# Embedding matmuls in the second expert quad, router logits by rows, and a ring slot refilled in two halves

**Profiler page.** How to read it: one execution, slowest core, us unless ns; L and a number is a source line. 1 busy time by engine, 2 the same in 40 slices (tenths; PEclk the granted TensorE clock), 3 DMA queues, 4 the chain that set the end, 5 groups by cost and what they waited for, 6 DMA issues and landing times.

```text
span 583.6 us, 6436 instructions
## 1 busy us (share of the span) xinstructions
PE 440.1 (75%) x2711; PEld 217.7 (37%) x2711; DVE 85.4 (15%) x245; ACT 74.4 (13%) x197; POOL 21.3 (4%) x42
## 2 busy tenths in 40 slices
PE   9999999998946864487448754875475596778993
PEld 8886544542512331123112411231124141444551
DVE  2005341520100110011001000100013010011116
ACT  4001142620001000000000000000000000021116
POOL 0108001000000000000000000000000000000000
PEclk9999999999967886878787778777886887899998
DMA  8999959789999999999999999999999999999941
GB/s 318 407 311 354 414 218 357 286 298 411 431 424 428 428 428 429 427 427 426 431 427 429 427 428 428 430 430 428 427 427 427 426 428 428 376 360 361 361 163 72
DMA packets 43225, 223.75 MB, mean 383 GB/s; under 512 B 4432, under 2 KB 21504, under 8 KB 32576
## 3 DMA queue, kind: packets, MB, share of 16 engines
q1 hardware_dynamic: 41472, 217.80, 91.9%
q0 software_dynamic: 1568, 5.52, 2.6%
q10 hardware_dynamic: 160, 0.07, 0.0%
HBM read 222.32 MB, written 1.06 MB: 383 GB/s over the span
## 4 chain that ended last, share of the span: by engine, by line
DMA 48%; PE 45%; SPq 2%; issue 2%; DVE 1%; ACT 1%; DVEq 0%; ACTq 0%
DMA ring<-in_w_down 20%; DMA ring<-in_w_up 19%; PE psum L1312 11%; DMA ring<-in_w_gate 9%; PE psum L1072 7%; PE psum L1292 5%; PE psum L1127 5%; PE psum L1437 3%; PE psum L1076 2%; PE psum L1265 2%; PE psum L1051 1%; PE psum L1392 1%; SPq L369 1%; PE psum L1220 1%; PE psum L1489 1%
## 5 line engine op out<-in xcount | busy, mean ns | idle before, releaser
L1312 PE MATMUL psum<-ring,bias_area 128*32 128x512 f32 x896 | 127.9, 727 | 93.6 <-DMA ring<-in_w_down 41.3
L1312 PEld LDWEIGHTS psum<-ring,bias_area 128*32 128x32 f32 x896 | 33.3, 129 | 168.9 <-issue 168.0
L1072 PE MATMUL psum<-hT,ring 128*128 128x256 f32 x192 | 42.1, 380 | 0.0
L1265 PEld LDWEIGHTS psum<-pool_area,h_sb 128*128 128x128 f32 x256 | 34.8, 216 | 19.1 <-issue 17.7
L1265 PE MATMUL psum<-pool_area,h_sb 128*128 128x128 f32 x256 | 36.5, 303 | 6.8 <-issue 6.2
L1437 PE MATMUL psum<-ring,bias_area 128*32 128x512 f32 x256 | 33.0, 674 | 10.4 <-DMA ring<-in_w_up 6.3
L1072 PEld LDWEIGHTS psum<-hT,ring 128*128 128x128 f32 x192 | 36.3, 190 | 5.4 <-issue 0.4
L1489 PE MATMUL psum<-ring,bias_area 128*128 128x512 f32 (+1 forms) x80 | 30.6, 517 | 0.4 <-ACT bias_area L575 0.4
L1127 PE MATMUL psum<-ring,hT 128*128 128x512 f32 x64 | 29.5, 599 | 0.0
L1392 PE MATMUL psum<-qk_area,pool_area 128*128 128x512 f32 x48 | 22.0, 601 | 5.4 <-DVE qk_area L928 5.4
L1292 PE MATMUL psum<-ring,bias_area 128*32 128x512 f32 x208 | 24.1, 595 | 0.7 <-ACT bias_area L546 0.7
(11 more groups left out here) (199 smaller groups left out, 319.7 us busy)
## 6 DMA issues: line engine op xcount, KB each, us to landing
ring<-in_w_down SPq DMA_DIRECT2D x32, 2048.0 KB, 17.8
ring<-in_w_gate SPq DMA_DIRECT2D x31, 2048.0 KB, 18.9
ring<-in_w_up SPq DMA_DIRECT2D x30, 2048.0 KB, 19.4
ring<-in_w_in SPq DMA_DIRECT2D x3, 2048.0 KB, 18.2
ring<-in_w_out SPq DMA_DIRECT2D x2, 2048.0 KB, 10.0
ring<-in_w_ple_gate SPq DMA_DIRECT2D x4, 1024.0 KB, 14.4
x_sb<-in_x SPq DMA_DIRECT2D x2, 512.0 KB, 4.4
ring<-in_w_in SPq DMA_DIRECT2D x1, 1024.0 KB, 8.8
```

What stands on the lines that cost most here:

```text
L1072: return pe.matmul(psum[:, chunk_bank[m], half:half + SEQ], w[c // 2][:, c % 2, P * m:P * m + P], hT[:, c, :], start=(c == 0 and m % 2 == ...
L1265: last = pe.matmul(psum[:, bank, P * (c % 4):P * (c % 4) + P], eighths(h_sb, t, c), select[:, t, :, :], start=(t == 0), stop=(t == 1))
L1312: last = pe.matmul(psum[SLOTS * e:SLOTS * e + SLOTS, bank, :], lhsT[:, SLOTS * e:SLOTS * e + SLOTS], slots[e][:, lo:lo + 512], start=start ...
```

**Old kernel.**

| what | value |
| --- | --- |
| time, median of 3 (lowest to highest) | 585.8 us (585.38 to 586.04) |
| profiled execution, its own time | 585.7 us |
| its span in the profile | 583.6 us |
| TensorE busy, mean granted clock | 440.1 us (75%), 0.876 |
| VectorE, ScalarE, GpSimd busy | 85.4, 74.4, 21.3 us |
| moved by DMA | 223.75 MB, mean 383 GB/s |
| chain that ended last | DMA 48%, PE 45% |

**Computes.**

```python
def hier_moe(h, w_r1, b_r1, w_r2, b_r2, w_gate, w_up, w_down):   # 4 groups x 8 experts, 1024 -> 512 -> 1024
    logits1 = h @ w_r1 + b_r1                                    # 4 groups, the best one is taken
    logits2 = einsum('td,gde->tge', h, w_r2) + b_r2              # 8 experts in it, the best two are taken
    ...
    for g in range(4):                                           # all 32 experts' weights are read
        a, u = einsum('td,edf->tef', h, w_gate[g]), einsum('td,edf->tef', h, w_up[g])
        hid = silu(a) * u * gates[:, g, :, None]
        y = y + einsum('tef,efd->td', hid, w_down[g])
    return y

x = x + concat(attention, pooling) @ w_out
x = x + hier_moe(rms_norm(x, g_ffn), ...)
gate = sigmoid(rms_norm(x, g_ple) @ w_ple_gate)
x = x + (p @ w_ple_proj) * gate          # p is 256 x 256, w_ple_proj 256 x 1024: the "embedding"
return rms_norm(x, g_final)
```

**Patch.**

- The embedding (transposes of p, eight matmuls, ScalarE's copies) moves from the routing chain into the second quad, behind its up matmuls; w_ple_proj is loaded by the GpSimd queue after the first quad, no longer before it. p is loaded in two parts, after the last attention matmul and after the ranks.
- The logits are computed token by row (16 matmuls with 40 columns, one accumulation for each tile) and no longer transposed, copied and multiplied with a stacking matrix.
- VectorE turns out both halves of the second tile, and takes one sum of squares from ScalarE.
- 14 filler matmuls stand between the logits and the ranks, and 2 behind the ranks, where embedding matmuls stood.
- Of unit 11, experts 0 and 1 are loaded early into free buffers; experts 2 and 3 go into unit 0's slot in two halves, the first as soon as unit 0's first matmuls are done.
- Two pieces of unit 2 and one of unit 11 are issued ahead of unit 10's load, another piece by the GpSimd queue.

The core of the diff:

```diff
 EARLY = (4, 2, 6)
+HALF_EARLY, HALF = 11, 2
 FIRST_EXPERT_UNIT = W_IN_UNITS + W_OUT_UNITS - len(EARLY)
...
-        w_ple_sb = bias_area[:, :].rearrange("p (c n) -> p c n", c=2)
+        w_ple_sb = pool_area[:, 768:2816].rearrange("p (c n) -> p c n", c=2)
...
-        pT = attn_area[:, 1536:2048].rearrange("p (c t) -> p c t", c=2)
-        p_sb = h_sb[:, 0, 512:1024].rearrange("p (t n) -> p t n", t=TILES)
+        pT = x_sb[:, 0, 512:1024].rearrange("p (c t) -> p c t", c=2)
+        p_sb = [attn_area[:, 2048:2304], consts[:, C_FLIP:C_FLIP + 2 * P]]
+        square_dump = bias_area[:, 0:512]
+        square_dump_vec = bias_area[:, 512:1024]
...
+        def load_half_early(queue, e):
+
+            queue.dma_start(half_early_place[e], w_down[0, HALF_EARLY % 4][:, e, :]).then_inc(half_early_in, 16)
...
+                    if stage == "first" and u == HALF_EARLY:
+                        sp.dma_start(expert_unit(position % RING)[:, HALF:, 512:], w_down[quad0 + q, part][:, HALF:, 512:]
+                                     ).then_inc(arrived[position % RING], 16)
+                    elif comes_by_part(stage, q, kind):
...
-            load_step(0, 0, slot_in, ring_free, 0, in_ring[:RING], "first")
-
+            load_step(0, 0, slot_in, ring_free, 0, in_ring[:RING - 1], "first")
+            sp.wait_ge(attn_ps, HEADS // 2)
+            load_early(sp, 1, (0, 1), second_early_in)
+            load_half_early(sp, 0)
+            load_step(0, 0, slot_in, ring_free, 0, in_ring[RING - 1:RING], "first")
             for t in range(TILES):
                 sp.wait_ge(summed, 2 * t + 2)
                 load_early(sp, 2, (t,), third_early_in_sp)
-            sp.wait_ge(squared, squares(1, 1) + 2)
-            load_early(sp, 1, (0,), second_early_in)
-            sp.wait_ge(logitsT_ps, 1)
+            sp.wait_ge(logits_ps, TILES)
             load_early(sp, 1, (2,), second_early_in)
-            sp.wait_ge(ple_ps, 2 * TILES)
-            load_early(sp, 1, (1, 3), second_early_in)
+            load_half_early(sp, 1)
+            sp.wait_ge(first_strips, 1)
+            sp.dma_start(expert_unit(ring_position(HALF_EARLY, True) % RING)[:, HALF:, 0:512],
+                         w_down[0, HALF_EARLY % 4][:, HALF:, 0:512]).then_inc(half_slot_in, 16)
             load_step(0, 0, slot_in, ring_free, 0, in_ring[RING:], "first")
...
+            def embedded_out():
+
+                act.wait_ge(pT_ps, 1)
+                act.copy(pT, psum[:, 6, :].rearrange("p (c t) -> p c t", c=2)).then_inc(pT_sb, 1)
+                for t in range(TILES):
+                    for half in range(2):
+                        act.wait_ge(ple_ps, 2 * t + half + 1)
+                        act.copy(ple[t][:, 512 * half:512 * half + 512], psum[:, 6 + half, :]).then_inc(ple_sb, 1)
             act.wait_ge(later_gains_in, 32)
-            for t in range(TILES):
-                square(1, 0, t, half_of(h_sb, 0, t), summed, 2)
-                turned_out(1, t, 4 + 2 * t, hT, 0)
+            square(1, 0, 0, half_of(h_sb, 0, 0), summed, 2)
+            turned_out(1, 0, 4, hT, 0)
+            square(1, 0, 1, half_of(h_sb, 0, 1), summed, 2)
+            square(1, 1, 0, half_of(h_sb, 1, 0), summed, 4)
             root_of(1, 0)
-            for half in range(2):
-                square(1, 1, half, half_of(h_sb, 1, half), summed, 4)
             root_of(1, 1)
             load_table(ACT.Exp)
...
+                        embedded_out()
...
-            pool.dma_start(p_sb, p_dram).then_inc(p_in, 16)
...
             load_early(pool, 0, (2, 3), first_early_in)
-            pool.dma_start(w_ple_sb, w_ple).then_inc(w_ple_in, 16)
+            load_early(pool, 1, (3,), second_early_in_pool)
             load_early(pool, 2, (2, 3), third_early_in)
+            pool.wait_ge(attn_ps, HEADS // 2)
+            pool.dma_start(p_sb[0], p_dram[0]).then_inc(p_in, 16)
+            pool.wait_ge(rank_ps, 2)
+            pool.dma_start(p_sb[1], p_dram[1]).then_inc(p_in, 16)
             pool.wait_ge(main_s["scattered"], 2)
             pool.dma_start(g_final_row, a["g_final"].rearrange("(o n) -> o n", o=1)).then_inc(gain_row_in, 16)
+            pool.dma_start(w_ple_sb, w_ple).then_inc(w_ple_in, 16)
...
             base_of(1, 0)
             dve.wait_ge(later_gains_in, 32)
-            for t in range(TILES):
-                turned_out(1, t, 5 + 2 * t, hT, 1)
-            base_of(1, 1)
+            turned_out(1, 0, 5, hT, 1)
+            dve.wait_ge(summed, 2 * TILES)
+            done(dve.tensor_tensor_reduce(square_dump_vec, half_of(h_sb, 1, 1), half_of(h_sb, 1, 1), 1.0, 0.0, ALU.mult,
+                                          ALU.add, sum_sq[:, sum_column(1, 1, 1):sum_column(1, 1, 1) + 1]))
+            dve.tensor_scalar(base[:, 3:4], sum_sq[:, sum_column(1, 1, 1):sum_column(1, 1, 1) + 1], 1.0 / D, EPS,
+                              ALU.mult, ALU.add).then_inc(based, 1)
+            for half in (1, 0):
+                turned_out(1, 1, 6 + half, hT, half)
...
-            dve.wait_ge(logitsT_ps, 1)
-            dve.tensor_copy(logitsT, psum[0:LOGIT_ROWS, 6, 0:SEQ]).then_inc(logitsT_sb, 1)
-            dve.wait_ge(logits_ps, 1)
+            dve.wait_ge(router_ready, 3 + GROUPS)
             for t in range(TILES):
+                dve.wait_ge(logits_ps, t + 1)
                 last = dve.scalar_tensor_tensor(out=logits[:, t, 0:LOGIT_COLS],
-                                                in0=psum[:, 7, 64 * t:64 * t + LOGIT_COLS],
+                                                in0=psum[:, 5 - t, 0:LOGIT_COLS],
...
             pe.wait_ge(attnT_sb, 3)
             mix(2, 0, False, False)
-            pe.wait_ge(p_in, 16)
-            pe.wait_ge(probs_sb, HEADS)
-            for c in range(2):
-                for t in range(TILES):
-                    last = pe.transpose(psum[:, 6, SEQ * c + P * t:SEQ * c + P * t + P],
-                                        p_sb[:, t, c * P:(c + 1) * P], ident)
-            last.then_inc(pT_ps, 1)
             pe.wait_ge(attnT_sb, 4)
             mix(3, 0, False, True)
             mix(2, 1, False, False)
             mix(3, 1, False, True)
             for t in range(TILES):
-                if t:
-                    pe.wait_ge(pT_sb, 1)
-                    pe.wait_ge(attnT_sb, 4)
                 turn(1, t, h_sb)
-            def embed(t, half, c):
-
-                last = pe.matmul(psum[:, 2 * t + half, :], pT[:, c, t * P:(t + 1) * P],
-                                 w_ple_sb[:, c, 512 * half:512 * half + 512], start=(c == 0), stop=(c == 1))
-                if c == 1:
-                    last.then_inc(ple_ps, 1)
-
-            pe.wait_ge(w_ple_in, 16)
-            embed(0, 0, 0)
-            pe.wait_ge(router_ready, 5 + GROUPS)
-            pe.wait_ge(turned_act, 4)
-            pe.wait_ge(turned_vec, 4)
-
-            for c in range(4):
-                for part in range(2):
-                    last = pe.matmul(psum[SECOND_HALF * part:SECOND_HALF * part + GROUPS + EXPERTS, 6, 0:SEQ],
-                                     router[:, 4 * part + c, :], hT[:, 4 * part + c, :],
-                                     start=(c == 0), stop=(c == 3), skip_group_check=True)
-            last.then_inc(logitsT_ps, 1)
-            embed(0, 0, 1)
-            pe.wait_ge(logitsT_sb, 1)
-            for t in range(TILES):
-                last = pe.matmul(psum[:, 7, 64 * t:64 * t + LOGIT_COLS], logitsT[:, t * P:(t + 1) * P],
-                                 stacked, start=True, stop=True)
+            pe.wait_ge(router_ready, 3 + GROUPS)
+
+            def logits_of(t, c, start, stop):
+
+                return pe.matmul(psum[:, 5 - t, 0:LOGIT_COLS], hT[:, c, t * P:(t + 1) * P], router[:, c, :],
+                                 start=start, stop=stop)
+
+            pe.wait_ge(turned_act, TILES + 1)
+            pe.wait_ge(turned_vec, TILES + 1)
+            for c in range(8):
+                last = logits_of(0, c, c == 0, c == 7)
             last.then_inc(logits_ps, 1)
-            embed(0, 1, 0)
-            embed(0, 1, 1)
-            embed(1, 0, 0)
-            embed(1, 0, 1)
-            embed(1, 1, 0)
+            for half in (1, 0):
+                pe.wait_ge(turned_vec, TILES + (2 if half else 3))
+                for c in range(4 * half, 4 * half + 4):
+                    last = logits_of(1, c, c == 4, c == 3)
+            last.then_inc(logits_ps, 1)
+            stay_warm(0, 14)
             pe.wait_ge(chosen, 1)
             taken = small[:, 6, :, :]
             pe.matmul(psum[:, 7, 0:64], earlier, taken, start=True, stop=False, skip_group_check=True)
             pe.matmul(psum[:, 4, 0:32], ones, taken[:, 0, :], start=True, stop=False, skip_group_check=True)
             pe.matmul(psum[:, 4, 0:32], ones, taken[:, 1, :], start=False, stop=True, skip_group_check=True
                       ).then_inc(rank_ps, 1)
-            embed(1, 1, 1)
+            stay_warm(0, 2)
+
+            def embed():
+
+                pe.wait_ge(p_in, 16 * TILES)
```

(95 more changed lines are left out.)

**Forecast.** DMA was taken to bound the kernel from about 122 to 560 us. A routing chain 2.5 to 3 us shorter, against 2.45 us for w_ple_proj, left a 0.1 to 0.5 us gain: 585.4 us, range 583.4 to 586.6.

**Outcome.** Change in run time: +0.24%.

The changed kernel took 587.36 us (median of 10 runs, 586.93 to 588.39) against 585.84 us before (10 runs, 585.30 to 586.48). The ratio is 1.0024, 95% interval 1.0016 to 1.0032: slower by about 1.4 us. Timed a second time, it took 587.07 us against 585.95 us, ratio 1.0018 (1.0008 to 1.0027). The profiled execution took 587.36 us; its span is 585.3 us where 583.6 us stood.

What follows compares the result with a forecast made beforehand.

Steps and rivals of the forecast that it cites:

- The stream of weights from about 122 us to 560 us sets the end: Long middle of the kernel: DMA engines never idle, 428 GB/s, so the end moves by what the change does to loads.
- The megabyte joins the saturated stream and costs 2.45 us: Load of w_ple_proj: leaves the time with holes for the saturated stream, 1.05 MB at 428 GB/s, 2.45 us.
- The early pieces of unit 11 do not offset it: Before the saturated stream: unit 11 comes partly early, but unit 12's release by TensorE sets where the stream begins.
- the 2.4 us that the prediction held open: Start of the stream: if unit 12 were less bound than read, the buffered megabyte would add up to 2.4 us.
- The routing chain gets 2.5 to 3 us shorter: Routing chain ahead of unit 12's load: logits 2.2 us earlier plus 0.3 us at the gather, together some 2.5 to 3 us.
- The transposes of p were worth the 0.4 us: Routing chain: the transposes of p leave it, 0.4 us, included in the 2.2 us for the logits.
- the embedding matmul ahead of the gather: End of the routing chain: the last embedding matmul ends after the selection matrix is ready; moving it gives back 0.3 us.
- The third: Logits by rows in the routing chain: at VectorE about 109.3 us, not 111.49; 2.2 us earlier including the transposes' 0.4.
- The upper end, 3 us: Routing chain: top of the estimated gain of some 2.5 to 3 us.
- TensorE work in the second quad costs nothing: Long DMA-saturated middle: TensorE is busy for only 131 of 200 us, so its work there costs nothing.
- The strongest way to slower: Routing chain gains only 1.2 us, logits waiting for VectorE's added square and copies; 2.45 us paid in full, 587.0 us.
- A chance of 0.14: Whole kernel: the predicted chance of being slower by over 0.2%.

**Why the prediction was wrong.**

The main cause of the loss is the load of w_ple_proj. Its 1 MB was issued at 87 us, where the DMA engines had idle time to spare (busy for 0.14 of 80 to 85 us and 0.51 of 85 to 90 us), and the change moved it to 150 us, into the long stream of weight loads in which they have none. There it costs its whole transfer. With that load alone added to the kernel before, the kernel took 588.58 us against 585.95 us (2.6 us slower); with it left out of the changed kernel, that took 583.74 us against 587.36 us, and the stream was 2.4 us shorter. What the routing chain gained did not pay for it: the stream started 1.1 and 1.4 us earlier in two executions, or 1.8 us in both when counted from TensorE's first projection matmul.

- **The stream of weights from about 122 us to 560 us sets the end, and what counts is when it starts and what it carries.** Right. The DMA engines moved 427 GB/s from 200 to 400 us after, 428 before, and in the first profile the growth of the span is the sum of start (1.12 us earlier), length (2.48 us longer) and tail (0.34 us longer).
- **The megabyte joins the saturated stream and costs 2.45 us.** Right, in mechanism and size: 2.40 us with the load taken away, 2.41 us with it added to the kernel before.
- **The early pieces of unit 11 do not offset it, since TensorE releases unit 12.** Right. With unit 11 loaded whole again the profiled span was 585.4 us against 585.3 us; the hole at 125 to 130 us closed and that at 115 to 120 us grew. Nor did the buffered megabyte give the 2.4 us that the prediction held open.
- **The routing chain gets 2.5 to 3 us shorter.** This is the step that failed; it is the mis-sized term of the sum. Unit 12's load, the first of the second quad, which the chain releases, came 1.12 and 1.43 us earlier in the two profiles of the changed kernel. Some of that is chance: the first microseconds were longer in these two executions than in the one before. Counted from the first projection matmul (7.82 us before, 8.47 and 8.18 us after) the gain is 1.77 and 1.79 us. Two of its three parts held. The transposes of p were worth the 0.4 us (the residual addition of the second tile came 0.43 us earlier, counted so), and the embedding matmul ahead of the gather 0.34 us against 0.3. The third did not: the forecast gave the logits 1.8 us beyond those 0.4, and they gave 1.1 us, as the first step of the choice of experts shows (111.95 us before, 111.06 us after, of which 0.65 us is the first microseconds).

  What the forecast missed there is TensorE's time. The logits by rows are 16 float32 matmuls, 32 records in the trace, in 3.66 us, where there had been 8 matmuls, 16 records, in 1.92 us. The prediction counted VectorE's copies (0.69 us each, which held: two in 1.28 us) and named no price for the matmuls beside them. These are small, but not short: 0.114 us a record with 40 moving columns, where the fillers, with the same 128 stationary columns and 128 moving ones, take 0.120 us. The old ones, with 256 moving columns, took 0.120 us each as well; they had only 36 stationary columns and wrote by turns into two halves of the output, while records with 128 stationary and 256 moving columns take 0.22 us here (192 in 42.1 us, in the kernel before), all at a granted clock of 1.00. So the new form needs twice as many records and no cheaper ones. VectorE had turned out the last half at 108.65 us, and the matmuls ended at 110.73 us, two microseconds later, without a pause in between.

  The upper end, 3 us, had no term of its own beyond the 2.5.
- **TensorE work in the second quad costs nothing.** Right as far as the runs can tell. Without the load of w_ple_proj, but with the embedding's work there, the stream was as long as before (427.05 against 426.97 us). Without the work, but with the load, it was 429.16 us, and the kernel took 586.51 us; four executions with both had 429.45 to 429.99 us. That leaves at most some tenths of a us, and two executions of one kernel differ by 0.37 us. The prediction's reason was incomplete all the same. It compared busy shares over 200 us, not the slack of the single hand-over: with load and work the third quad's up loads were issued at 207.5 and 205.7 us, and at 202.2 or 202.3 us when one of the two was left out.
- **The strongest way to slower: a chain that gains only 1.2 us, with the 2.45 us paid in full, 587.0 us.** The time came out like this, 587.36 and 587.07 us, and in part by luck. The logits did come late, though for TensorE's matmuls and not for VectorE's copies. But the chain's own gain was 1.8 us, and with it this sum gives 586.5 us; the rest came from elsewhere (below). A chance of 0.14 was too low for it all the same: the sum set a fixed price of 2.45 us against an estimate barely larger, so that a small error in the estimate turned the sign.

The change does contain a true gain, and it is the chain's: with 14 more filler matmuls in the chain the gather came 2.3 us later and so did unit 12's load, while with unit 11 loaded whole again the load came as early as with it split. No run took the new logits, the moved transposes or the moved embedding matmul back alone; their shares are read from the trace.

The Trainium skill, page "TensorE: Matmul & The Clock Gate", section "LDWEIGHTS (loading the stationary operand)", says that a weight load takes a time that goes with its columns, about P / 1.2 ns, whatever the rows; for 128 columns that is an estimate of 107 ns. The trace agrees in the pace: the 32 weight loads beside the new logits took 3.65 us together, one every 114 ns. A single load lasts longer there than the estimate, 0.19 us with 128 columns and 0.11 us with 36, and neighbours overlap. The old form had the router's 36 columns as the stationary operand, the one that is loaded as weights; the new one has 128 columns of the activations. That its matmuls are paced by their weight loads is a reading of these numbers, which no run tested.

What stays open is the size of the loss. The times differ by 1.1 and 1.5 us. Counted from the first projection matmul, the spans of the two profiles of the changed kernel are both 1.1 us longer than before. The load costs 2.4 us and the chain gives back 1.8 us, which makes 0.6; the other 0.4 to 0.5 us lie in a stream that is 0.1 and 0.4 us longer than the load explains and in what follows the stream, 0.3 and 0.1 us. The embedding's work beside the load may have a part in it, but one kernel's executions differ by as much. What the times have beyond 1.1 us may be the first microseconds; how often these are long in each kernel was not measured.

**What to carry to other kernels.**

Where a saturated stream of loads follows a stretch with idle DMA time, bytes moved in the idle time can hide there (what they cost, no run here priced), and bytes in the stream cost their transfer (2.4 us for 1 MB here): moving a load across that border must be paid with a start of the stream that comes earlier by more than the load's time. Buffering more before the border gained nothing here, because the next load waited for a slot that TensorE releases; look for the instruction that releases it. And when two small terms of opposite sign decide the sum, price every step of the uncertain one from rows of its own kind. A float32 matmul with 128 stationary columns, two records in the trace, cost 0.23 us here with 40 moving columns and 0.24 us with 128. And when two profiles differ by a microsecond, compare them from a common instruction that the change does not touch, and not from zero.

**What was not expected of the hardware.**

- Matmul records with 40 moving columns and 128 stationary ones followed each other at 0.114 us (32 records in 3.66 us), those with 128 moving columns at 0.120 us (14 fillers, 28 records in 3.37 us) and those with 256 moving columns at 0.22 us (192 in 42.1 us). With 36 stationary columns, and outputs by turns at partition 0 and 64, the ones with 256 moving columns followed each other at 0.120 us (16 in 1.92 us).
- The first microseconds varied by up to 0.8 us between executions of the same instructions: the 16 records of the transposes of x took from 1.97 to 2.74 us, and a delay there was still there when unit 11 was issued 110 us later (8.47 against 7.64 us at the first projection matmul, 120.54 against 119.70 us at unit 11). Why x comes later in some executions was not looked into.
